# Reordering copies, loads and transposes in the samples' attention of a decoder step

**Trace summary.** The page is one execution under the profiler, slowest core; times in us unless marked ns, Lnnn a source line. Parts: engine busy times, 40 slices in busy tenths (PEclk is TensorE's granted clock), DMA queues, the critical chain, the costliest instruction groups (busy, mean ns, idle before and its releaser), DMA issues. The chain is left out here.

```text
span 1142.8 us, 16349 instructions
## 1 busy us (share of the span) xinstructions
PE 1045.4 (91%) x5907; PEld 853.6 (75%) x5908; DVE 595.7 (52%) x978; ACT 481.9 (42%) x749; POOL 147.3 (13%) x136
## 2 busy tenths in 40 slices
PE   4999999999899997988999559999999999999990
PEld 3779999999766655646888448888888778888870
DVE  4421350110266664434355655665589967458845
ACT  5431110111466663433333343455467745437534
POOL 0000000000100000001000031222224342323320
PEclk9999999999999998989999779999999999999995
DMA  6416121102530006666333566568799977869766
GB/s 214 129 48 253 56 56 56 30 28 78 137 138 1 2 1 236 227 245 205 111 113 123 198 239 207 190 229 294 234 375 380 367 253 262 292 199 367 248 197 239
DMA packets 95873, 207.31 MB, mean 181 GB/s; under 512 B 12560, under 2 KB 34873, under 8 KB 95787
## 3 DMA queue, kind: packets, MB, share of 16 engines
q1 hardware_dynamic: 88332, 179.89, 44.1%
q0 software_dynamic: 7488, 26.71, 8.8%
HBM read 175.75 MB, written 37.08 MB: 186 GB/s over the span
## 5 line engine op out<-in xcount | busy, mean ns | idle before, releaser
L605 PE MATMUL bank<-xT_hi,w_hi 128*128 128x384 f32 (+1 forms) x432 | 94.7, 327 | 0.0
L605 PE MATMUL bank<-xT_rest,w_hi 128*128 128x384 f32 (+1 forms) x432 | 93.9, 326 | 0.0
L605 PE MATMUL bank<-xT_hi,w_rest 128*128 128x384 f32 (+1 forms) x432 | 93.9, 325 | 0.0
L2238 PE MATMUL y<-down_hi,hidT_hi 128*128 128x512 f32 x192 | 77.2, 402 | 2.2 <-ACT hidT_hi L2085 2.2
L2203 PE MATMUL gate<-gate_hi,rowsT_hi 128*128 128x512 f32 x192 | 77.4, 403 | 0.7 <-ACT rowsT_hi L2060 0.7
L2204 PE MATMUL gate<-gate_rest,rowsT_hi 128*128 128x512 f32 x192 | 78.0, 406 | 0.0
L1871 DVE TENSOR_TENSOR down_rest<-w_down,down_hi 128x2048 fp32r<-128x2048 f32 x32 | 71.8, 2285 | 10.3 <-ACT down_hi L1866 9.4
L2204 PE MATMUL up<-up_rest,rowsT_hi 128*128 128x512 f32 x192 | 75.7, 394 | 0.0
L1871 DVE TENSOR_TENSOR gate_rest<-w_gate,gate_hi 128x2048 fp32r<-128x2048 f32 x32 | 73.0, 2283 | 4.7 <-ACT gate_hi L1866 4.7
L2203 PE MATMUL up<-up_hi,rowsT_hi 128*128 128x512 f32 x192 | 75.3, 392 | 0.0
L2239 PE MATMUL y<-down_rest,hidT_hi 128*128 128x512 f32 x192 | 75.1, 391 | 0.0
(11 more groups left out here) (310 smaller groups left out, 2089.4 us busy)
## 6 DMA issues: line engine op xcount, KB each, us to landing
w_gate<-in_w_gate SPq DMA_DIRECT2D x16, 2048.0 KB, 13.1
w_up<-in_w_up SPq DMA_DIRECT2D x16, 2048.0 KB, 13.7
w_down<-in_w_down SPq DMA_DIRECT2D x16, 2048.0 KB, 14.8
stage<-in_w_in SPq DMA_DIRECT2D x6, 1536.0 KB, 7.1
k_cache<-in_cache_b_k SPq DMA_DIRECT2D x8, 768.0 KB, 7.2
bias_scratch<-bias_one_row SPq DMA_DIRECT2D x1, 5800.0 KB
mixT<-in_x_prompt SPq DMA_DIRECT2D x8, 512.0 KB, 4.4
x<-in_x_prompt SPq DMA_DIRECT2D x8, 512.0 KB, 4.4
```

The lines of the kernel that those rows point to most:

```text
L605: ins = nc.tensor.matmul(bank[3 * (n % 2) + i][:, 0:m], w_tiles(wt, n // CH + 1)[:, k, cols], xt[:, k, c:c + m], start=(k == 0 and x == 0) ...
L2238: nc.tensor.matmul(y[j][:, :], hidT_hi[:, k, :], moe.hi["down"][half][:, k, cols], start=(k == 0), stop=False)
```

**Old kernel.**

- median of 3 runs: 1143.67 us (1143.56 to 1144.16)
- the profiled execution: 1144.6 us
- its span in the profile: 1142.8 us
- mean granted TensorE clock: 0.963
- busy, share of the span: TensorE, DVE, ACT, POOL: 91%, 52%, 42%, 13%
- A's and B's attention for the samples: about 437 to 517 us of the span

**Computes.**

```python
def reference(...):
    # per layer: x = x + mixer(rmsnorm(x)) @ w_out ; x = x + hier_moe(rmsnorm(x))
    ...

def gather_attention(q, k_all, v_all, idx, dist, table):   # the samples' attention
    ...
    logits = jnp.einsum('bthgd,btmhd->bhgtm', q, kg).astype(jnp.float32) * ATTN_SCALE + bias
    logits = jnp.where(valid, logits, NEG_INF)
    lse = jax.nn.logsumexp(logits, axis=-1)
    p = jnp.exp(logits - lse[..., None])
    o = jnp.einsum('bhgtm,btmhd->bthgd', p.astype(vg.dtype), vg)
    return o, jnp.moveaxis(lse, -1, 1)

# A: window 128, 4 query and 2 key heads, learned sinks (apply_sinks)
# B: 6 heads, branches (window, dilation) = (128,1), (512,4), (2048,16), combined by their softmax denominators
```

**Change tried.** For the first pair, the key copies of DVE and ACT stand ahead of parts of A's softmax: ACT copies keys of samples 0 and 1 before A's two exponentials; DVE copies the keys of sample 0 before A's bias and maximum, and those of sample 1 right after. The three copies that sort the bias by key tile go from DVE to GpSimd, and DVE waits for them before the first pair's maximum. The load of output-weight tiles 2 to 4 is issued behind the keys of samples 2 and 3 and the values of sample 1. For the last pair, the transposes of the probabilities move from the last round into the third pair's values, ahead of the products with the new rows; the copies out of PSUM and `groups` follow this order.

```diff
--- before.py
+++ after.py
@@ -768,10 +768,11 @@
             add("aprobs", x)
         for r in range(PAIRS):
             add_keys(r + 1)
-            if r:
+            if 0 < r < PAIRS - 1:
                 add("sout", r - 1)
             add("sprobs", r, 0, 4)
             add("sprobs", r, 4, 3)
+        add("sout", PAIRS - 2)
         add("sout", PAIRS - 1)
 
         def by_act(n):
@@ -931,10 +932,10 @@
                 for hh in range(2):
                     r0 = DH * (2 * hh + j)
                     sp.dma_start(w_out[DH * hh:DH * hh + DH, j, :], io["w_out"][r0:r0 + DH, :]).then_inc(w_out_loaded, 16)
-            load_w_out(2, 5)
             load_k(2)
             load_k(3)
             load_v(1)
+            load_w_out(2, 5)
             for r in range(1, PAIRS):
                 if r + 1 < PAIRS:
                     load_k(2 * r + 2)
@@ -972,6 +973,14 @@
             pool.wait_ge(new_k, 1)
             pool.wait_ge(valued, DUOS)
             nc.gpsimd.tensor_copy(new_keys, KT[:, 1:4, SEQ:TOK]).then_inc(q_blocked, 1)
+
+            pool.wait_ge(sbias_copied, 64)
+            pool.wait_ge(turned, groups_of("ka")[-1] + 1)
+            nc.gpsimd.tensor_copy(bias_tiles[:, 0:FARK].rearrange("p (k c) -> p k c", k=2),
+                                  bias_sb[:, 0:FARK].rearrange("p (c k) -> p k c", k=2)).then_inc(q_blocked, 1)
+            nc.gpsimd.tensor_copy(bias_tiles[:, FARK:FARK + NEARK].rearrange("p (k c) -> p k c", k=4),
+                                  bias_sb[:, FARK:FARK + NEARK].rearrange("p (c k) -> p k c", k=4)).then_inc(q_blocked, 1)
+            nc.gpsimd.tensor_copy(bias_tiles[:, FARK + NEARK:SK], bias_sb[:, FARK + NEARK:SK]).then_inc(q_blocked, 1)
 
         @block.scalar
         def _(act):
@@ -1014,11 +1023,11 @@
             take_all(act, 0, "ka")
             act.wait_ge(sink_ready, 1)
             act.wait_ge(turned, groups_of("probs", UNITS - 1)[-1] + 1)
+            for b in (0, 1):
+                take_all(act, 0, "ks", b)
             for x in range(2):
                 act.wait_ge(biased, UNITS + x + 1)
                 exp(x, UNITS + PAIRS + x, AK, sink_rows[:, :])
-            for b in (0, 1):
-                take_all(act, 0, "ks", b)
             take_all(act, 0, "aprobs")
 
             def take_values(r):
@@ -1034,12 +1043,15 @@
                 else:
                     act.wait_ge(turned, groups_of("sprobs", r - 2)[-1] + 1)
                 exp(r, UNITS + r, SK, None)
+                if r == PAIRS - 1:
+                    take_all(act, 0, "sprobs", r)
                 if r:
                     take_values(r - 1)
                 take_all(act, 0, "ks", 2 * r + 2)
                 take_all(act, 0, "ks", 2 * r + 3)
                 take_all(act, 0, "sout", r - 1)
-                take_all(act, 0, "sprobs", r)
+                if r < PAIRS - 1:
+                    take_all(act, 0, "sprobs", r)
                 if r == 0:
                     act.wait_ge(w_out_loaded, 80)
                     act.wait_ge(q_blocked, HEADS + 1)
@@ -1128,22 +1140,22 @@
             take_all(dve, 1, "ka")
             dve.wait_ge(sink_spread, 1)
             nc.vector.tensor_copy(sink_rows[:, :], value[1][:, 0:1]).then_inc(sink_ready, 1)
+            def take_keys(b):
+                if b < NB:
+                    if b >= 2:
+                        dve.wait_ge(scored, UNITS + b)
+                    nc.vector.tensor_copy(kT_s[:, b % 2, :, P * SKT:SK], new_keys[:, :, NT * b:NT * b + NT]).then_inc(new_k, 1)
+                    take_all(dve, 1, "ks", b)
+
+            dve.wait_ge(q_blocked, HEADS + 1)
+            take_keys(0)
             dve.wait_ge(sbias_copied, 64)
             dve.wait_ge(turned, groups_of("probs", UNITS - 1)[-1] + 1)
             dve.wait_ge(scored, UNITS + 1)
             for x in range(2):
                 nc.vector.tensor_tensor_reduce(negs[:, x, 0:AK], score[0][:, AK * x:AK * x + AK], bias_sa[:, :], -1.0, 0.0 - MASK,
                                                ALU.add, ALU.min, neg_max[:, UNITS + PAIRS + x:UNITS + PAIRS + x + 1]).then_inc(biased, 1)
-
-            def take_keys(b):
-                if b < NB:
-                    if b >= 2:
-                        dve.wait_ge(scored, UNITS + b)
-                    nc.vector.tensor_copy(kT_s[:, b % 2, :, P * SKT:SK], new_keys[:, :, NT * b:NT * b + NT]).then_inc(new_k, 1)
-                    take_all(dve, 1, "ks", b)
-
-            dve.wait_ge(q_blocked, HEADS + 1)
-            take_keys(0)
+            take_keys(1)
             for x in range(2):
                 col = UNITS + PAIRS + x
                 dve.wait_ge(exped, UNITS + x + 1)
@@ -1151,16 +1163,11 @@
                 step(nc.vector.tensor_tensor(denom[:, col:col + 1], denom[:, col:col + 1], sink_e[:, col:col + 1], ALU.add))
                 step(nc.vector.reciprocal(recip[:, col:col + 1], denom[:, col:col + 1]))
                 nc.vector.tensor_scalar(probs[:, x, 0:AK], probs[:, x, 0:AK], recip[:, col:col + 1], None, ALU.mult).then_inc(scaled, 1)
-            dve.wait_ge(turned, groups_of("ka")[-1] + 1)
-            step(nc.vector.tensor_copy(bias_tiles[:, 0:FARK].rearrange("p (k c) -> p k c", k=2),
-                                       bias_sb[:, 0:FARK].rearrange("p (c k) -> p k c", k=2)))
-            step(nc.vector.tensor_copy(bias_tiles[:, FARK:FARK + NEARK].rearrange("p (k c) -> p k c", k=4),
-                                       bias_sb[:, FARK:FARK + NEARK].rearrange("p (c k) -> p k c", k=4)))
-            step(nc.vector.tensor_copy(bias_tiles[:, FARK + NEARK:SK], bias_sb[:, FARK + NEARK:SK]))
-            take_keys(1)
             take_all(dve, 1, "aprobs")
             for r in range(PAIRS):
                 col = UNITS + r
+                if r == 0:
+                    dve.wait_ge(q_blocked, HEADS + 4)
                 dve.wait_ge(scored, UNITS + 1 + 2 * r + 2)
                 dve.wait_ge(exped, UNITS + 2 + (r - 1 if r >= 2 else 0))
                 nc.vector.tensor_tensor_reduce(negs[:, r % 2, 0:SK], score[(r + 1) % 2][:, 0:SK], bias_tiles, -1.0, 0.0 - MASK,
@@ -1170,8 +1177,11 @@
                 nc.vector.tensor_scalar(probs[:, r % 2, 0:SK], probs[:, r % 2, 0:SK], recip[:, col:col + 1], None, ALU.mult).then_inc(scaled, 1)
                 take_keys(2 * r + 2)
                 take_keys(2 * r + 3)
+                if r == PAIRS - 1:
+                    take_all(dve, 1, "sprobs", r)
                 take_all(dve, 1, "sout", r - 1)
-                take_all(dve, 1, "sprobs", r)
+                if r < PAIRS - 1:
+                    take_all(dve, 1, "sprobs", r)
                 dve.wait_ge(act_step, QT_N + 2 + r + 1)
                 nc.vector.tensor_tensor(w_out_rest[:, r, :], w_out[:, r, :], w_out_hi[:, r, :].bitcast(F32), ALU.subtract)
                 if r == 0:
@@ -1324,20 +1334,8 @@
                                            start=old and b == 0, stop=not old and b == NB - 1, skip_group_check=True)
             ins.then_inc(valued, 1)
 
-            def turn_values(r):
-                pe.wait_ge(values_taken, r + 1)
-                (n,) = groups_of("sout", r)
-                bank = bank_for(n)
-                for c in range(CH):
-                    ins = nc.tensor.transpose(bank[:, P * c:P * c + P], values_s[:, P * c:P * c + P], ident[:, :])
-                ins.then_inc(turned, 1)
-
-
-            for r in range(PAIRS):
-                if r + 1 < PAIRS:
-                    turn_keys(r + 1)
-                if r:
-                    turn_values(r - 1)
+            def turn_sample_probs(r):
+
                 pe.wait_ge(scaled, 2 + r + 1)
                 for n in groups_of("sprobs", r):
                     bank = bank_for(n)
@@ -1346,12 +1344,31 @@
                         m = P if x < SKT else NT
                         ins = nc.tensor.transpose(bank[0:m, P * (x - k):P * (x - k) + P], probs[:, r % 2, P * x:P * x + m], ident[:, :])
                     ins.then_inc(turned, 1)
+
+            def turn_values(r):
+                pe.wait_ge(values_taken, r + 1)
+                (n,) = groups_of("sout", r)
+                bank = bank_for(n)
+                for c in range(CH):
+                    ins = nc.tensor.transpose(bank[:, P * c:P * c + P], values_s[:, P * c:P * c + P], ident[:, :])
+                ins.then_inc(turned, 1)
+
+
+            for r in range(PAIRS):
+                if r + 1 < PAIRS:
+                    turn_keys(r + 1)
+                if r:
+                    turn_values(r - 1)
+                if r < PAIRS - 1:
+                    turn_sample_probs(r)
                 if r + 1 < PAIRS:
                     sample_scores(r + 1)
                 wait_taken(pe, groups_of("sprobs", r)[-1])
                 for b in (2 * r, 2 * r + 1):
                     pe.wait_ge(v_place(b)[1], 48 if r == PAIRS - 1 else 48 * (r + 1))
                 for x in range(SKT + 1):
+                    if x == SKT and r == PAIRS - 2:
+                        turn_sample_probs(PAIRS - 1)
```

(22 more changed lines are left out.)

**Effect.** Faster: a run takes 0.68% less time than it did.

| | kernel before | changed kernel |
|---|---|---|
| median, 14 runs each | 1141.4 us (1137.26 to 1145.59) | 1133.35 us (1130.22 to 1137.19) |
| ratio, 95% interval | 1 | 0.9932 (0.9921 to 0.9943) |
| the profiled execution | 1144.6 us | 1136.06 us |
| its span | 1142.8 us | 1134.3 us |
| mean granted TensorE clock | 0.963 | 0.965 |

The kernel became 0.68% faster by the ratio, 7.8 us of 1141.4 (6.5 to 9.0 by the interval); the two medians differ by 8.05 us.

What follows compares the result with a forecast made beforehand. TensorE, busy 91% of the span, was taken to set the pace. Terms of 2.6 + 2.7 + 1.8 + 2.5 = 9.6 us, a little left to new small waits, gave 1134.6 us, range 1131.5 to 1139.5.

Steps and rivals of the forecast that it cites:

- Closed gaps in the first pair: First pair's key transposes to first scores: TensorE's waits for DVE and ACT copies go, A's reductions stay; 2.6 us.
- The clock of the first scores: First pair's scores: with the gaps closed they run at the 2.4 GHz level, 4.13 us instead of 6.82; 2.7 us.
- Closed gaps ahead of the last values: Last pair: probabilities turned within the third pair's values cost about 0.9 us there; later transposes, copy and waits go; 1.8 us.
- The clock of the last values: Last pair's values: 6.57 us at clock 0.63 become 4.1 at full clock; another 2.5 us.
- A little left to new small waits: Taken off the 9.6 us sum: a little of the gain is lost to new small waits.
- The load order gives nothing by itself: Next pair's keys ahead of 1.5 MB of output weights: TensorE reached them without a wait before, so no gain.
- The danger that GpSimd's sort or the late weights hold up the pairs: Strongest way to end slower: DVE's copies, ACT and next pairs delayed, low clock in new gaps; about 1146.5 us, slower 0.03.

**Why the prediction was right, and what it sized wrongly.**

The main cause of the 7.8 us is that TensorE's waits around the samples' attention were taken away, in the first pair (more than half of the gain) and ahead of the last pair's values (about a third), and that the matmuls behind the first of these waits regained the 2.4 GHz level, those behind the second in the executions in which they would have lost it. The first pair's part alone kept 4.3 us of the gain (ratio 0.9962), the last pair's alone 2.4 us (0.9979).

- **Closed gaps in the first pair, forecast 2.6 us: right, a little low.** From the first key transposes to the first scores it took 8.1 to 8.4 us in three executions with the old order, and 5.12 with the new: 3.0 to 3.3 us. Two errors in the term nearly cancel, and that is luck. The two waits for copies that went were 2.9 us together. I had also counted the 0.70 us ahead of the first scores as closed, and it stayed, 0.70 us in both kernels. And I had charged 0.9 us for A's two reductions between the copies. They start at 440.09 and the next 128x384 copy at 440.61, about 0.5 us, and the timeline shows no idle time of TensorE between the key transposes beside them.
- **The clock of the first scores, forecast 2.7 us: right, and shown by an experiment.** With the waits they took 6.82, 7.11 and 7.06 us in three executions, at 0.57 to 0.60 of full speed over the stretch; without them 4.13 us in the four that have the new order. With the old copy order kept and only extra transposes in the waits they took 4.13 us too, at 1.00, beside 415 GB/s of loads (413 in the slow case). The Trainium skill, TensorE: Matmul & The Clock Gate, section What's actually happening, says that the gate sets TensorE's clock by how busy it has lately been; the trace agrees at this place: it was busy for 0.78 us of the 3.46 ahead of the slow scores.
- **Closed gaps ahead of the last values, forecast 1.8 us: right.** From the start of the third pair's values to the last ones 8.76, 8.67 and 8.35 us with the old order became 6.86: 1.5 to 1.9 us.
- **The clock of the last values, forecast 2.5 us: the term that was mis-sized.** One trace showed 6.5 us instead of 4.0, and I booked the difference as a fixed price. With the same gaps they took 6.50, 5.04 and 4.02 us in three executions: a loss of 2.5, 1.0 and 0 us. The gap is closed in each execution, the clock is won only in those in which it would have fallen.
- **"A little left to new small waits", 0.5 us: the wait came, but not by the change.** The third pair's values waited 1.0 us for a load in the changed kernel. With the old load order put back TensorE's stretch ahead of them was 4.19 us, with only the last pair's part undone 3.96, in the kernel before 4.48 and 4.38, in the changed one 5.13 (the scores included). It varies with the execution and with no part of the change that was tried.
- **"The load order gives nothing by itself": no gain was found.** With the old order put back the second pair's keys were still there when TensorE came, at a ratio of 0.9943 (0.9929 to 0.9958), which overlaps the changed kernel's 0.9932 (0.9921 to 0.9943). A gain of a microsecond or two is not excluded by the times.
- **The danger that GpSimd's sort or the late weights hold up the pairs: it did not come about.** The sort ended at 437.81 us and was needed at 447.68. On DVE, behind the keys, it ended 2.56 us ahead of DVE's next work. By the traces only its place in DVE's list had mattered; the times (0.9945 with the sort on DVE, 0.9932 to 0.9959) do not decide it.

The forecast change was 9.1 us, measured 7.8 (6.5 to 9.0). The sum of the terms was 9.6, and the one that varies, the last values' clock, accounts for most of the excess: at the mean of the three executions, 1.2 us, it would have been 8.3. The forecast time of 1134.6 us came close to 1133.35 partly by luck, because the kernel before measured 1141.4 us over 14 runs and not 1143.67.

One loss was not foreseen, and it is not certain. The first two passes of the output projection, behind the last values, took 9.66 to 10.07 us in the four executions with the last pair's part moved, and 8.97, 8.99, 9.01 and 10.24 us in the four without it. By the means 0.6 us is given back there, but one of the four goes against it.

A tempting story fell. In the changed kernel's one trace, A's values and the second pair's transposes took 13.16 us instead of 11.56, at a lower clock, as if the clock's gain were partly paid back. With the last pair's part undone it took 11.50, with the old load order 11.50, with the sort on DVE 11.61, with the gaps merely filled 11.56. The 1.6 us belong to that execution, a slow one (1136.06 us at a median of 1133.35). The whole program's times spread over 8 us (1137.3 to 1145.6 for the kernel before), and such falls of the clock in different places are part of it. A fall at this place is common to all eight traces: over the second pair's transposes the granted clock was 0.62 to 0.76. TensorE had been busy with A's transposes and its small value products for 4.42 us of the 5.04 ahead of them in the kernel before, at 1.00. So idle waits as long as those of the first pair are not all that precedes a fall, and no run tried to remove this one.

Open: filling the gaps gained 2.6 us (1.0 to 4.3) in the timings where its trace and that of before differ by 6.3 us up to the output projection. The profiled executions of the kernel before took 1144.6 and 1146.0 us, above its medians of 1140.7 to 1141.5 over many, so they may show the low clock more than a timed one does. How often each place runs slow in timed executions is not known. So of the 7.8 us the closed gaps' 4.5 to 5.2 us are seen in each trace, and the clock's share of about 3 us is the rest, which no run times alone.

The timed executions do show that the clock rose. Over 34 of the kernel before the span averaged 1139.5 us and the mean granted clock 0.9638, over 14 of the changed kernel 1131.7 us and 0.9679. The span times the share that lacks to full clock is 41.2 and 36.3 us. By this estimate 4.9 us (3.2 to 6.6) of the 7.7 us went with the clock. It counts low clock while TensorE waits as well as while it works, so part of the closed gaps is in it: in the kernel before, the clock was 0.80 over the 3.46 us ahead of the first scores.

**What to carry to other kernels.**

A wait of TensorE can cost twice: itself (here 3.0 to 3.3 us in the first pair), and the slow matmuls behind it if the clock falls (here 2.7 to 3.0 us). Look which copies stand in the lists of DVE and ACT ahead of the ones TensorE waits for, and move side work behind them, before moving it to another engine. Take the waits as a firm gain, but a clock loss at a place as firm only when several executions show it; one trace is a draw, for losses before a change as for those that seem to come with it.

**What the runs showed of the hardware.**

GpSimd took twice as long for the largest sorting copy as DVE (1.23 against 0.62 us), and a small copy of DVE beside it took six times as long as alone. The changed kernel's timeline:

```profile
436.45 1.23 POOL L981 COPY ka_cache<-bias_sb 128x512 f32<-128x512 f32 x1
...
436.67 1.04 DVE L1147 COPY kT_s<-V 128x24 f32<-128x24 f32 x1
```

and the kernel before, where DVE did both:

```profile
443.15 0.62 DVE L1157 COPY ka_cache<-bias_sb 128x512 f32<-128x512 f32 x1
...
444.00 0.17 DVE L1142 COPY kT_s<-V 128x24 f32<-128x24 f32 x1
```

The copy of 24 columns took 1.04 us instead of 0.17, and ended just after GpSimd's. The same pair of 1.23 and 1.04 us stands in two more executions with the sort on GpSimd; with the sort on DVE the small copy took 0.17 us. It cost nothing here, since DVE's next copy waited for TensorE until 438.31. The Trainium skill, SBUF — State Buffer, section SBUF: two separate sides, tells of a port pair that GpSimd shares with some of DVE's instructions and that one instruction holds until it ends; these rows agree with it. That DVE's copies out of PSUM were slowed by GpSimd is not seen: the 128x512 one, which starts at 436.00 and has GpSimd's first sorting copy beside it from 436.10, took 0.69 us in both kernels.
